# Down biases behind the down product in the first expert block, and nine unread products ahead of the tokens

## What was changed

In block 0, the turning of the router weights and the products with the down biases come behind the down product; ScalarE's copy of the turned weights and VectorE's copies to the accumulator are moved to match. In addition, TensorE's program of this phase begins with nine matmuls of 128x128 by 128x512 whose result nothing reads.

```diff
+WARM = 9
@@ block.tensor
+            for n in range(WARM):
+                nc.tensor.matmul(h_bank(1, 1), con("ident"), con("before")[:, 0, :], start=True, stop=True)
             for t in range(TC):
                 pe.wait_ge(s["htok_ready"], t + 1)
@@ block_turn of TensorE
+                pe.wait_ge(s["s_ready"], j + 2)
+                gather()
+                pe.wait_ge(s["a_ready"], j + 1)
+                for k in range(4):
+                    mm = nc.tensor.transpose(A[:, k * P:(k + 1) * P], B.a[:, k:HALF:4], con("ident"))
+                mm.then_inc(s["a_turned"], 1)
+                gathered_turn(j + 1)
+                pe.wait_ge(s["at_ready"], j + 1)
                 if first:
                     pe.wait_ge(s["wtok_ready"], 1)
                     pe.wait_ge(s["listed"], 1)
                     for t in range(TC):
                         mm = nc.tensor.matmul(A[0:E, t * P:(t + 1) * P], B.wtok[:, t, :], con("ident"), start=True, stop=True)
                     mm.then_inc(s["wtok_turned"], 1)
-                pe.wait_ge(s["s_ready"], j + 2)
-                gather()
+                wide(landed, "d", lambda k: B.aT[:, k % 4, side(k // 4)], Y, "down_half", None)
                 if first:
                     pe.wait_ge(s["wtok_copied"], 1)
                     down_biases()
-                pe.wait_ge(s["a_ready"], j + 1)
-                for k in range(4):
-                    mm = nc.tensor.transpose(A[:, k * P:(k + 1) * P], B.a[:, k:HALF:4], con("ident"))
-                mm.then_inc(s["a_turned"], 1)
-                gathered_turn(j + 1)
-                pe.wait_ge(s["at_ready"], j + 1)
-                wide(landed, "d", lambda k: B.aT[:, k % 4, side(k // 4)], Y, "down_half", None)
@@ block_turn of ScalarE
-                if first:
-                    act.wait_ge(s["wtok_turned"], 1)
-                    nc.scalar.copy(B.wtok_t[0:E], A[0:E, 0:T].rearrange("p (a b) -> p a b", b=P)).then_inc(s["wtok_copied"], 1)
                 gathered_copy(j + 1)
                 act.wait_ge(s["a_turned"], j + 1)
                 nc.scalar.copy(B.aT, A.rearrange("p (k t) -> p k t", t=P)).then_inc(s["at_ready"], 1)
                 turned_copy(j + 1)
+                if first:
+                    act.wait_ge(s["wtok_turned"], 1)
+                    nc.scalar.copy(B.wtok_t[0:E], A[0:E, 0:T].rearrange("p (a b) -> p a b", b=P)).then_inc(s["wtok_copied"], 1)
@@ block_turn of VectorE
-                for t in range(TC):
-                    if first:
-                        dve.wait_ge(s[f"scattered{t}"], 1)
-                        nc.vector.tensor_copy(B.acc[:, t, :], X[t].rearrange("p b c -> p (b c)")).then_inc(s[f"added{t}"], 1)
-                    else:
+                if not first:
+                    for t in range(TC):
                         add(t, j, e)
                 dve.wait_ge(s["down_half"], 2 * j + 2)
                 nc.vector.tensor_copy(B.y, Y).then_inc(s["y_ready"], 1)
+                if first:
+                    for t in range(TC):
+                        dve.wait_ge(s[f"scattered{t}"], 1)
+                        nc.vector.tensor_copy(B.acc[:, t, :], X[t].rearrange("p b c -> p (b c)")).then_inc(s[f"added{t}"], 1)
```

## The program it belongs to

```python
def _moe_ffn(h, w_router, b_router, w_gate, b_gate, w_lin, b_lin, w_down, b_down):
    ...
    logits = (xf @ w_router + b_router).astype(jnp.float32)
    top_logit, top_e = lax.top_k(logits, TOP_K)
    top_w = jax.nn.softmax(top_logit, axis=-1)
    ...
    def expert_block(args):
        idx, wts, e = args
        xb = x_pad[idx]
        a = _clamped_swiglu(xb @ w_gate[e] + b_gate[e], xb @ w_lin[e] + b_lin[e])
        y = a @ w_down[e] + b_down[e]
        return (y * wts[:, None]).astype(h.dtype)
    ...
    out = jnp.zeros((n_tok + 1, D), h.dtype).at[row_tok].add(y.reshape(n_rows, D))
```

## The kernel as it stood

| what | value |
|---|---|
| median of three runs | 2682.45 us (2682.30 to 2684.92) |
| the profiled execution | 2684.33 us, its span 2682.1 us |
| mean granted TensorE clock | 0.977 |
| last matmul ahead of the phase starts | 1677.77 us |
| VectorE's write of the first half of the tokens, and the first transposes that wait for it | 1686.94 to 1688.2 us, 1688.28 us |
| granted clock, 1682 to 1714 us | 0.50 |
| granted clock, from 1716 us on | 1.00 |
| the lin product of block 0 (32 entries in the chain of waits) | 6.87 us |
| a later block, lin product to lin product | 27.7 us |
| data rate, 1800 to 2600 us | 428 to 429 GB/s, DMA share 1.01 |

### Profiler output for the unedited kernel

One profiled execution on the slowest core, in us unless ns is written; L12 is line 12 of the kernel. 1 busy time (PEld: TensorE's weight loads), 2 busy tenths in 40 slices (PEclk: granted clock), 3 DMA queues, 4 the chain that ended last, 5 costly groups with the idle time before them and its releaser, 6 DMA issues. The chain is left out here.

```text
span 2682.1 us, 33027 instructions
## 1 busy us (share of the span) xinstructions
PE 2493.1 (93%) x12876; PEld 1664.0 (62%) x12877; DVE 1212.1 (45%) x1963; ACT 858.4 (32%) x1390; POOL 28.2 (1%) x57
## 2 busy tenths in 40 slices
PE   7998999899899899989979999799999999999997
PEld 6787888688688789868867788333333333333332
DVE  5555756665565575666554465522112112211212
ACT  5344454444344545444444444201001000100101
POOL 0000000000000000000000000000000000000000
PEclk9999999899899999989999999799999999999999
DMA  8754444664674434366452124799999999999985
GB/s 317 251 176 144 130 137 132 235 235 157 225 246 157 150 126 142 126 237 235 156 166 70 65 87 126 325 429 430 427 429 428 428 430 427 429 428 428 430 350 203
DMA packets 113468, 687.31 MB, mean 256 GB/s; under 512 B 20673, under 2 KB 22097, under 8 KB 87793
## 3 DMA queue, kind: packets, MB, share of 16 engines
q1 hardware_dynamic: 105840, 656.47, 63.4%
q0 software_dynamic: 7520, 29.37, 3.1%
q10 hardware_dynamic: 2, 0.01, 0.0%
HBM read 683.70 MB, written 2.11 MB: 256 GB/s over the span
## 5 line engine op out<-in xcount | busy, mean ns | idle before, releaser
L2172 PE MATMUL ps<-wexp_all_second,con_all_whole 128*64 128x512 f32 x3168 | 707.3, 596 | 29.0 <-DMA wexp_all_second<-in_w_lin 28.5
L2172 PEld LDWEIGHTS ps<-wexp_all_second,con_all_whole 128*64 128x64 f32 x3168 | 221.1, 137 | 470.7 <-issue 397.3
L514 DVE TENSOR_TENSOR lo_first<-raw_first,hi_first 128x1024 fp32r<-128x1024 f32 x264 | 308.0, 1220 | 35.4 <-ACT hi_first L471 35.4
L244 PE MATMUL ps<-hi_first,h_hi_first 128*128 128x512 f32 x704 | 285.2, 405 | 23.2 <-DVE lo_first L514 23.2
L245 PE MATMUL ps<-lo_first,h_hi_first 128*128 128x512 f32 x704 | 280.3, 398 | 0.0
L246 PE MATMUL ps<-hi_first,h_lo_first 128*128 128x512 f32 x704 | 280.0, 398 | 0.0
L471 ACT CAST hi_first<-raw_first 128x1024 fp32r<-128x1024 f32 x264 | 259.8, 1054 | 13.5 <-DMA raw_first<-in_ffn_wgu 13.5
L244 PE MATMUL ps<-h_hi_first,w_hi_first 128*128 128x256 f32 x848 | 246.2, 290 | 4.4 <-DVE w_lo_first L975 4.1
L246 PE MATMUL ps<-h_hi_first,w_lo_first 128*128 128x256 f32 x848 | 238.7, 281 | 0.0
L245 PE MATMUL ps<-h_lo_first,w_hi_first 128*128 128x256 f32 x848 | 238.4, 281 | 0.0
L975 DVE TENSOR_TENSOR w_lo_first<-raw_first,w_hi_first 128x1024 fp32r<-128x1024 f32 x122 | 148.6, 1222 | 151.7 <-ACT w_hi_first L886 151.0
(11 more groups left out here) (436 smaller groups left out, 3336.3 us busy)
## 6 DMA issues: line engine op xcount, KB each, us to landing
wexp_all_second<-in_w_gate SPq DMA_DIRECT2D x64, 2048.0 KB, 23.0
wexp_all_second<-in_w_lin SPq DMA_DIRECT2D x64, 2048.0 KB, 25.6
wexp_all_second<-in_w_down SPq DMA_DIRECT2D x64, 2048.0 KB, 20.5
raw_first<-in_ffn_wgu SPq DMA_DIRECT2D x176, 512.0 KB, 5.1
raw_first<-in_w_mix SPq DMA_DIRECT2D x138, 512.0 KB, 3.4
raw_first<-in_ffn_wd SPq DMA_DIRECT2D x88, 512.0 KB, 5.1
raw_second<-in_w_mix SPq DMA_DIRECT2D x57, 512.0 KB, 3.4
wada_first<-in_w_ada POOLq DMA_DIRECT2D x48, 512.0 KB, 5.6
```

The costliest lines, as they stand in the source:

```text
L244: nc.tensor.matmul(out, w_hi, x_hi, start=start, stop=False, skip_group_check=True)
L514: nc.vector.tensor_tensor(lo[:, slot], raw[:, slot], hi[:, slot].bitcast(F32), ALU.subtract).then_inc(s[f"{kind}_lo"], 1)
L2172: mm = nc.tensor.matmul(dst[side(half), :], lhs(k), B.wexp[2 * "gld".index(kind) + part][:, k % 4, half * HALF:(half + 1) * HALF], start=( ...
```

## Measured

New time over old: 0.9982, so close to no change.

| what | before | after |
|---|---|---|
| median of 21 runs each | 2683.52 us (2681.03 to 2686.70) | 2679.01 us (2674.46 to 2683.03) |
| ratio after to before, 95% interval | | 0.9982 (0.9976 to 0.9989) |
| span of the profiled execution | 2682.1 us | 2676.7 us |
| first expert load issued, block 0's gate load for expert 1 issued | 1679.32 us, 1717.04 us (37.72 us apart) | 1678.38 us, 1712.11 us (33.73 us apart) |
| no transfers, summed from 1 us stretches: at the gate load, at the down load, at block 1's gate load, at block 1's down load | 8.6, 3.5, 0, 0 us | 4.4, 0, 2.9, 1.1 us |

The kernel is 4.5 us faster by the medians. About 1 us of the 5.4 us between the two spans lies ahead of the phase (1679.32 against 1678.38 us), where the change does nothing.

A forecast was written before the change was run, and what follows sets the result against it. The stream of weight loads was taken to bound the kernel. Closing its holes of 8.6 and 3.4 us was worth at most 12.0 us; the forecast was 2671.5 us, between 2669.5 and 2679.5 us.

The forecast's parts named there:

- The end is set by the holes in the weight stream: From 1750 us weight loads run back to back at 429 GB/s; their start and two holes before set the end.
- the bound of 12.0 us for closing both: Holes of 8.6 us at block 0's gate product and 3.4 us at its down product; closing both gains no more.
- Nine unread products of 0.9 us end before the tokens come: In TensorE's idle stretch from 1678 us, nine products at full clock take near 8 us, ending before tokens at 1688 us.
- The way to the other side: Clock falls during the nine products: they take 16 us, tokens wait some 6 us, about 2685 us; slower had chance 0.05.
- The clock then holds through the light router stage: After the nine products, full clock lasts through the router stage to block 0's gate product, so both holes close.
- lesser case: The clock falls while TensorE waits for VectorE's selection in the router stage; about 9 us of gain are left.
- a clock that falls at once: The clock falls right after the nine products, ahead of the router stage; 3 to 5 us of gain are left.
- Moved, the bias products run where block 1 has time to spare: The 3.63 us of bias products go behind block 0's down product, which comes about 3.3 us earlier; block 1 absorbs them.

## Review

### Why the prediction was wrong

The forecast was 11 us faster (2671.5 us, in a range of 2669.5 to 2679.5 us); measured were 4.5 us (2679.01 us, ratio 0.9982, 0.9976 to 0.9989), at the slow end of that range. The main cause of the measured outcome: the change closed about half of the first gap in the stream of weight loads (the wait for block 0's gate product) and moved the second one (the wait for its down product) to a later place. The first gap shrank from 8.6 to 4.4 us and no further, because TensorE's clock fell to half again ahead of the first expert's gate product; the second, 3.5 us, closed, but 2.9 and 1.1 us opened behind the bias products.

- **The end is set by the holes in the weight stream: right.** In the kernel after and six variants of it the change of the median was within 1.2 us of the change of the holes. With both holes closed (the clock held by six more unread products, and the bias products left out) the kernel took 2672.60 us against 2683.49, 10.9 us less, with 0.8 us of holes, so the bound of 12.0 us for closing both was right in size.

- **Nine unread products of 0.9 us end before the tokens come: right.** They ran from 1678.4 to 1686.4 us at full clock, and the first transposes started at 1687.34 us, as soon as VectorE had written them. The way to the other side, in which they delay the tokens, did not happen.

- **The clock then holds through the light router stage: this step failed.** It held through the logits, which took 1.97 and 1.99 us instead of 3.45 and 3.46, and fell at 1694.0 us, as VectorE made its selection. Gather and gate product ran at half as before (3.72 and 9.57 us). The prediction had this fall as a lesser case, worth about 9 us with the second gap, of 3.4 us by its count, closed for good, which it was not. The 5.6 us that this leaves for the first gap were too many as well: it shrank by 4.2 us, and the logits gave 1.5 us a round where 1.7 were counted. That 4.5 us also lies among the 3 to 5 us that the prediction gives for a clock that falls at once is chance, since the clock did hold through the logits. With six more unread products in that stage the clock stayed at 1.00, the gather took 1.91 us and the product 6.87, the next expert's gate load left 4.35 us earlier in the phase, and the time fell to 2675.74 us.

- **Moved, the bias products run where block 1 has time to spare: this step failed too.** The first half of the step held: the down product started 5.84 us behind the end of the lin product instead of 8.81, so 3.0 us earlier where 3.3 were counted. But behind the down product the bias products stand for 4.0 us ahead of block 1's gate product, which frees the buffers of the next expert. With the bias products left out of the whole change the kernel took 2675.61 us, 3.4 us less, and the gap at 1743 us was gone. The price was double: their length, and a clock that fell to half 3.1 us into them (at 1738.4 us), so that block 1's gate product took 7.90 us instead of 6.87. The move alone, without the unread products, took 2685.26 us against 2683.68 (ratio 1.0005, 0.9997 to 1.0014): nothing gained. The unread products alone took 2679.46 us: all of the measured gain.

In the kernel after the clock fell in the bias products while the profile has TensorE busy 10.00 of 10 us (1730 to 1740 us). The Trainium skill ("TensorE: Matmul & The Clock Gate", section "HAM oscillation — how this bites in real kernels") ties such falls to gaps in which TensorE waits for data. The trace agrees for the idle stretch ahead of the tokens in the kernel before (no matmul from 1678 to 1688 us, clock at 0.50 from 1682 us), and does not for the bias products, around which the profile shows no such gap.

The Trainium skill ("DMA: Bandwidth & Descriptors", section "Anatomy of one DMA — SWDGE (gpsimd) path") says, in its account of transfers that GpSimd issues, that a semaphore is waited for on the sequencer that issues, and the DMA engines only work off their queues. Here SyncE issues the loads, and the traces fit this: the transfers stop when the first expert's loads are through, and start again about 1 us after SyncE's issue at 1717.04 us in the kernel before and 1712.11 us after.

What stays open: why the clock fell during or right behind the bias products in four changed kernels with them, but not in the kernel before, where the same products ran from 1731.20 us for 3.63 us at 1.00. With four products of 128 rows and other data in their place it did not fall in the one profile taken, and that gave 0.7 us by the medians, within the spread of the runs; so that the 32 rows are the reason is not shown. A place for the bias products that opens no gap was not tried.

### What to carry to other kernels

Where a stream of loads sets the end, price a change by the gaps in the stream, and follow each piece of work that is moved to the next product that frees a buffer: a piece that leaves one such product's way and enters the next one's has only moved the gap. Work that is to keep TensorE's clock up has to reach as far as the product that counts, through every thin stage between; read the granted clock in short stretches there, since a mean over the run (0.977 before, 0.978 after) hides it. And test the halves of a change apart: here one half carried all of the gain and the other none.

### What the runs showed of the hardware that was not expected

The clock fell from 1.00 to 0.50 in the middle of back-to-back matmuls: in the profiles of the whole change, of the unread products alone, of the move alone and of the kernel with six more unread products, each time during or right behind four products of 32 rows by 512 columns. It did not fall in the kernel before, where the same products ran at 1.00, nor where four products of 128 rows stood in their place.

How soon the clock came back differed between kernels that did the same work there: counted from the start of block 0's gate product it took 4.9 us in the kernel before, 5.3 in the kernel after, and 2.2 us both with the unread products alone and with the bias products left out of the whole change. That gate product took 9.35, 9.57, 8.01 and 8.05 us in these four, so in single profiles this alone moved the next load by up to 1.6 us.
